# A pipelined attention that turns its probabilities one step earlier, and a compression that walks one row half after the other

## The chip, the cores and the metric

The kernel runs on one core of a Trainium2 chip. Its engines work side by side and wait for one another through semaphores: TensorE (PE in the profile, its weight loads PEld) multiplies matrices, VectorE (DVE) and ScalarE (ACT) compute on elements, GpSimd (POOL) and SyncE (SP) hardly matter here. The metric is device time in microseconds, the median of several runs. The profile comes from one execution, taken by the hardware profiler.

## The reference, cut to what matters

The program computes a first block (a recurrent token mixer and 32 experts) and then, from its output, a second block of two layers. Each layer of the second block holds the three attentions that the change touches:

```python
for l in range(DEPTH_2):
    h = _rmsnorm(x, norm_g[l])
    z = h @ w_in[l]
    o_a = _nsa(...) * silu(nsa_silu)            # compressed + selected + window attention, gated
    o_b = _fox(...) * silu(fox_silu)            # attention with a forget bias on the scores
    o_m = _memory_xattn(...) * silu(mem_silu)   # attention to 256 memory rows
    x = x + merge(o_a, o_b, o_m) @ w_out[l]
```

Each attention is softmax(q kT + bias) times v, in float32, over 512 positions. Ahead of `_nsa`, keys and values are compressed: 31 overlapping blocks of 32 positions by 64 channels go through a product with a weight of 2048 x 128, a silu, and a second small product.

## The kernel before, in words

The program is a sequence of stages. Each stage gives every engine a list of instructions and ends with a barrier of all engines, so a stage's time adds to the total. The second block's layer runs twice, as a hardware loop over two layers. The experts and the large products of the first block and of the layer are untouched.

`attention` (line 1789) is called three times a layer: for NSA with 32 units, for the forget attention (tiles named `fox_`) with 16, for the memory attention (`mem_`) with 8. A unit is a block of 128 queries against n keys for two heads (two lanes, one in partitions 0 to 63 and one in 64 to 127; in the memory attention two query blocks). In the first two n is 128, 256, 384 and 512 in turn: in NSA each size comes twice in a row, once for each of two key sets (`ksT`, `kwT`), and eight units make one output, in fox four. In the memory attention n is always 256 and two units make an output. Each unit passes seven pieces:

- `score` (TensorE, line 1804): products of queries and keys into one of two pairs of PSUM banks, then the mask product; in fox two products more for the bias. It waits until the exponentials of the unit two before have read that pair.
- `maximum` (VectorE, line 1878): row maxima and their negation.
- `exponentials` (ScalarE, line 1852): two activations with row sums.
- `normalise` (VectorE, line 1884): reciprocal, in NSA a gate, and two multiplications.
- `turn_probs` (TensorE, line 1815): transposes of the probabilities into a single pair of banks, which `turned_out` must have emptied.
- `turned_out` (ScalarE, line 1861): the copy of the transposes to `pT`.
- `values` (TensorE, line 1824): products of the transposed probabilities and the values; at an output's first unit in NSA also four products with the compressed part.

When an output is complete, VectorE multiplies it by its silu (line 1905). The order on each engine is fixed by three loops over t (lines 1842, 1868 and 1896), one for each engine; nothing else schedules.

`compress` (line 1679) computes, for keys (i = 0) and values (i = 1), sums over 32 positions l for two heads g. Head g stands in partitions 64 g to 64 g + 63 and has its own bank of PSUM. Each product has a weight of 64 x 128 and 31 moving columns, and as float32 it is two load and two multiply instructions: 128 of each for each i.

Of the kernel before, what the change touches and what calls it, by code (L numbers as in the profile page):

```python
# [1678 lines left out]
def compress(nc, ps, T, L, Z):  # L1679

    with stage(nc, "pe_t", "pe_out", "blk", "hid", "sg", "silu", "two", "two_out", "dve_step") as (
            block, pe_t, pe_out, blk, hid, sg, silu, two, two_out, dve_step):
        S = T["s"]

        @block.tensor
        def _(pe):
            for i in range(2):
                last = pe.transpose(ps[:, 0, i * 32:(i + 1) * 32], L["pe"][:, i, :, :].rearrange("p g d -> p (g d)"), S("ident")[0:32, 0:32])
            last.then_inc(pe_t, 1)
            for i in range(2):  # L1690
                pe.wait_ge(blk, i + 1)
                for l in range(32):
                    for g in range(2):
                        last = pe.matmul(ps[:, 1 + 2 * i + g, 0:NCMP], L["cw1"][i][g * HS:(g + 1) * HS, l, :],
                                         Z["blk"][g * HS:(g + 1) * HS, i, l, 0:NCMP], start=(l == 0), stop=(l == 31))
                last.then_inc(hid, 1)
            pe.wait_ge(silu, 2)
            for g in range(2):
                pe.matmul(ps[0:32, 5, g * HS:(g + 1) * HS], Z["hid"][:, 0, g, :], L["cw2"][:, 0, :], start=True, stop=True)
                for o in range(4):  # L1700
                    last = pe.matmul(ps[32 * o:32 * o + 32, 6, g * HS:(g + 1) * HS], Z["hid"][:, 1, g, :], L["cw2"][:, 1, :],
                                     start=True, stop=True)
            last.then_inc(two, 1)

        @block.vector
        def _(dve):
            done = Chain(dve, dve_step)
            done(dve.memset(Z["hid"][:, :, :, :], 0.0))
            dve.wait_ge(pe_out, 1)
            for i, src in enumerate((Z["kcT"], Z["vcT"])):  # L1710
                v = src[:, :].rearrange("p (n s) -> p s n", s=16)
                dve.tensor_tensor(Z["blk"][:, i, 0:16, 0:NCMP], v[:, :, 0:NCMP], bc(Z["peT"][:, i, 0:16], 2, NCMP), ALU.add)
                dve.tensor_tensor(Z["blk"][:, i, 16:32, 0:NCMP], v[:, :, 1:NCMP + 1], bc(Z["peT"][:, i, 16:32], 2, NCMP),
                                  ALU.add).then_inc(blk, 1)
            for i in range(2):
                dve.wait_ge(sg, i + 1)
                dve.tensor_tensor(Z["hid"][:, i, :, 0:NCMP], ps[:, 1 + 2 * i:3 + 2 * i, 0:NCMP],
                                  Z["hsg"][:, i, :, 0:NCMP], ALU.mult).then_inc(silu, 1)

        @block.scalar  # L1720
        def _(act):
            act.wait_ge(pe_t, 1)
            act.activation(Z["peT"][:, :, :], ps[:, 0, 0:64].rearrange("p (i l) -> p i l", i=2), ACT.Copy).then_inc(pe_out, 1)
            for i in range(2):
                act.wait_ge(hid, i + 1)
                act.activation(Z["hsg"][:, i, :, 0:NCMP], ps[:, 1 + 2 * i:3 + 2 * i, 0:NCMP],
                               ACT.Sigmoid).then_inc(sg, 1)
            act.wait_ge(two, 1)
            act.activation(Z["kcr"][:, :], ps[0:32, 5, 0:P], ACT.Copy).then_inc(two_out, 1)
            act.activation(Z["vc"][:, :], ps[:, 6, 0:P], ACT.Copy).then_inc(two_out, 1)  # L1730
            act.wait_ge(two_out, 2)
# [57 lines left out]
def attention(nc, ps, T, Z, units, outs):  # L1789
# [3 lines left out]
    with stage(nc, "scores", "top", "expd", "normed", "pt", "pt_out", "pv", "o_out", "dve_step") as (  # L1793
            block, scores, top, expd, normed, pt, pt_out, pv, o_out, dve_step):
        n = len(units)
        ends = {u["out"]: i for i, u in enumerate(units)}
# [4 lines left out]
        @block.tensor  # L1801
        def _(pe):
            def score(i):
                u = units[i]
                banks = [ps[:, (i % 2) * 2 + x, :] for x in range(2)]
                if i >= 2:
                    pe.wait_ge(expd, 2 * (i - 1))
                jobs = [[(lane["q"], lane["k"], 0, u["n"])] + lane["extra"] for lane in u["lanes"]]
                for e in range(len(jobs[0])):
                    for x in range(2):  # L1810
                        a, b, lo, hi = jobs[x][e]
                        mm = pe.matmul(banks[x][:, lo:hi], a, b, start=(e == 0), stop=(e == len(jobs[0]) - 1))
                mm.then_inc(scores, 1)

            def turn_probs(i):
                pe.wait_ge(normed, i + 1)
                if i >= 1:
                    pe.wait_ge(pt_out, i)
                for x in range(2):
                    for b in range(units[i]["n"] // P):  # L1820
                        mm = pe.transpose(ps[:, 4 + x, b * P:(b + 1) * P], Z["p"][:, i % NB, x, b * P:(b + 1) * P], S("ident"))
                mm.then_inc(pt, 1)

            def values(i):
                u = units[i]
                nk = u["n"] // P
                if starts[u["out"]] == i:
                    if u["out"] >= 2:
                        pe.wait_ge(o_out, u["out"] - 1)
                    for o, a, b in outs[u["out"]]["first"]:  # L1830
                        pe.matmul(o, a, b, start=True, stop=False)
                pe.wait_ge(pt_out, i + 1)
                for b in range(nk):
                    if u["joint"] is not None:
                        mm = pe.matmul(u["joint"], u["lanes"][0]["v"][b], Z["pT"][:, i % 2, :, b * P:(b + 1) * P], start=(b == 0), stop=(b == nk - 1))
                        continue
                    for x, lane in enumerate(u["lanes"]):
                        mm = pe.matmul(lane["o"], lane["v"][b], Z["pT"][:, i % 2, x, b * P:(b + 1) * P],
                                       start=(lane["start"] and b == 0), stop=(lane["stop"] and b == nk - 1))
                mm.then_inc(pv, 1)  # L1840

            for t in range(n + 3):
                if t < n:
                    score(t)
                if 0 <= t - 2 < n:
                    turn_probs(t - 2)
                if t >= 3:
                    values(t - 3)

        @block.scalar  # L1850
        def _(act):
            def exponentials(i):
                u = units[i]
                act.wait_ge(top, i + 1)
                if i >= NB:
                    act.wait_ge(pt, i - NB + 1)
                for x in range(2):
                    act.activation(Z["p"][:, i % NB, x, 0:u["n"]], ps[:, (i % 2) * 2 + x, 0:u["n"]], ACT.Exp, bias=Z["nm"][:, i % 4, x:x + 1],
                                   accum_out=Z["sum"][:, i % 4, x:x + 1]).then_inc(expd, 1)

            def turned_out(i):
                u = units[i]
                act.wait_ge(pt, i + 1)
                if i >= 2:
                    act.wait_ge(pv, i - 1)
                act.activation(Z["pT"][:, i % 2, :, 0:u["n"]], ps[:, 4:6, 0:u["n"]], ACT.Copy).then_inc(pt_out, 1)

            for t in range(n + 2):
                if t < n:
                    exponentials(t)  # L1870
                if t >= 2:
                    turned_out(t - 2)

        @block.vector
        def _(dve):
            done = Chain(dve, dve_step)

            def maximum(i):
                u = units[i]
                dve.wait_ge(scores, i + 1)  # L1880
                done(dve.tensor_reduce(Z["mx"][:, i % 4, :], ps[:, (i % 2) * 2:(i % 2) * 2 + 2, 0:u["n"]], AX_X, ALU.max))
                dve.tensor_scalar(Z["nm"][:, i % 4, :], Z["mx"][:, i % 4, :], -1.0, None, ALU.mult).then_inc(top, 1)
# [10 lines left out]
                    mm = dve.tensor_scalar(p, p, rs[:, x:x + 1], None, ALU.mult)  # L1893
                mm.then_inc(normed, 1)

            for t in range(n + 4):
                if 0 <= t - 1 < n:
                    normalise(t - 1)
                if t < n:
                    maximum(t)  # L1900
                i = t - 4
                if i >= 0 and ends[units[i]["out"]] == i:
                    dve.wait_ge(pv, i + 1)
                    o = outs[units[i]["out"]]
                    dve.tensor_tensor(o["to"], o["from"], o["silu"], ALU.mult).then_inc(o_out, 1)


# [660 lines left out]
```

## Time and profile before

| what | value |
|---|---|
| median of 3 runs | 4879.33 us (4878.64 to 4882.52) |
| the profiled execution | 4879.33 us, span 4877.3 us |
| TensorE busy, loads | 3650.7 us (75%), 2371.4 us (49%) |
| VectorE, ScalarE busy | 1704.8 us (35%), 1038.7 us (21%) |
| TensorE's mean granted clock | 0.854 of full speed |

The granted clock has two levels, 0.5 (1.2 GHz) and 1.0 (2.4 GHz); a value between them is the mean over a stretch. Busy times of different engines overlap. Times in the rows count from the start of the span. A wait is put down to the engine that released it.

### The profile page before, as it was taken

What the parts mean: (1) busy time and instruction counts of PE and PEld (TensorE: products, weight loads), DVE (VectorE), ACT (ScalarE), POOL (GpSimd) and SP (SyncE); (2) the same over time, 40 slices, a digit from 0 to 9 for tenths busy, and PEclk for the clock granted to TensorE, in tenths of its full rate; (3) what the DMA queues carried; (4) which work ended last, traced back from release to release, by engine and by line L of the source; (5) the groups of instructions that cost most, each with busy time, mean ns of one, the idle gap of its engine ahead of it and who ended that gap; (6) DMA issues with size and microseconds to landing.
All of it is one profiled execution on the core that took longest, in us unless ns stands there. A gap on an engine that the chain in (4) does not pass through costs nothing. (4 is left out here: it accounts for less than half of the span.)

```text
span 4877.3 us, 55361 instructions
## 1 busy us (share of the span) xinstructions
PE 3650.7 (75%) x20583; PEld 2371.4 (49%) x20584; DVE 1704.8 (35%) x2770; ACT 1038.7 (21%) x1828; POOL 94.6 (2%) x183
## 2 busy tenths in 40 slices
PE   4985757575733999899999918947579569576597
PEld 1545747575732323233333306844458458544486
DVE  5315555555532111011111152245533232445432
ACT  1112121212110111111111112314332223133321
POOL 0000000000000000000000100000000000000000
PEclk8997878787865999999999959958689789677898
DMA  8140000000025698999887932220022123200131
GB/s 317 50 174 14 1 1 1 1 1 1 1 82 191 230 393 334 400 397 385 314 323 284 352 112 90 78 36 1 1 79 77 55 95 102 39 1 1 61 95 52
DMA packets 237078, 636.80 MB, mean 131 GB/s; under 512 B 27124, under 2 KB 56564, under 8 KB 235860
## 3 DMA queue, kind: packets, MB, share of 16 engines
q1 hardware_dynamic: 219618, 586.83, 33.4%
q10 hardware_dynamic: 11044, 26.07, 1.5%
q0 software_dynamic: 6224, 21.24, 1.4%
q8 instruction: 133, 2.18, 0.2%
q14 instruction: 59, 0.48, 0.0%
HBM read 593.97 MB, written 40.11 MB: 130 GB/s over the span
## 5 line engine op out<-in xcount | busy, mean ns | idle before, releaser
L1188 PE MATMUL ps<-raw,ex_xT 128*64 128x512 f32 x3072 | 704.9, 603 | 31.7 <-DMA raw<-in_w_dram 31.4
L1188 PEld LDWEIGHTS ps<-raw,ex_xT 128*64 128x64 f32 x3072 | 206.0, 137 | 437.0 <-issue 366.7
L1279 DVE TENSOR_SCALAR ex_gl<-ps 128x256 f32<-128x256 f32 x96 | 40.8, 425 | 1038.6 <-PE ps L1188 1038.6
L1188 PE MATMUL ps<-raw,ex_aT 128*64 128x512 f32 x1536 | 353.2, 597 | 13.8 <-DMA raw<-in_w_dram 12.5
L1188 PEld LDWEIGHTS ps<-raw,ex_aT 128*64 128x64 f32 x1536 | 104.1, 136 | 217.5 <-issue 185.1
L1503 PE MATMUL ps<-zhi,hh_z 128*128 128x512 f32 (+1 forms) x448 | 170.0, 380 | 27.8 <-DVE zlo L1572 27.8
L2008 PE MATMUL ps<-uhi,u_hh 128*128 128x512 f32 x384 | 151.2, 394 | 49.9 <-DVE ulo L2054 49.9
L663 PE MATMUL ps<-unit_x,unit_m 128*128 128x128 f32 x960 | 153.8, 313 | 45.9 <-DVE unit_xt L763 31.3
L1572 DVE TENSOR_TENSOR zlo<-oT,zhi 128x1024 fp32r<-128x1024 f32 (+1 forms) x72 | 84.5, 1174 | 267.0 <-ACT zhi L1540 266.5
L672 PE MATMUL ps<-unit_xt,unit_y 128*128 128x128 f32 x960 | 177.6, 282 | 0.0
L2054 DVE TENSOR_TENSOR ulo<-oT,uhi 128x2048 fp32r<-128x2048 f32 x36 | 82.6, 2293 | 256.3 <-ACT uhi L2031 256.3
L1504 PE MATMUL ps<-zlo,hh_z 128*128 128x512 f32 (+1 forms) x448 | 169.6, 379 | 0.0
L1505 PE MATMUL ps<-zhi,hl_z 128*128 128x512 f32 (+1 forms) x448 | 169.3, 378 | 0.0
L663 PEld LDWEIGHTS ps<-unit_x,unit_m 128*128 128x128 f32 x960 | 134.8, 219 | 59.8 <-issue 39.0
L718 ACT ACTIVATE unit_y<-ps 128x512 f32<-128x512 f32 x120 | 71.7, 597 | 422.8 <-PE ps L663 422.8
L670 PE MATMUL ps<-unit_y,unit_xt 128*128 128x128 f32 x768 | 154.7, 285 | 0.0
L2009 PE MATMUL ps<-ulo,u_hh 128*128 128x512 f32 x384 | 150.8, 393 | 0.0
L2010 PE MATMUL ps<-uhi,u_hl 128*128 128x512 f32 x384 | 150.7, 392 | 0.0
L422 PE MATMUL ps<-hT,modb 128*128 128x512 f32 x320 | 142.6, 601 | 8.1 <-DMA modb<-in_w_in_dram 8.1
L672 PEld LDWEIGHTS ps<-unit_xt,unit_y 128*128 128x128 f32 x960 | 145.2, 198 | 0.0
L761 DVE COPY_PREDICATED unit_x<-mixing,ps 128x512 f32<-128x512 uint32 x96 | 70.4, 733 | 194.3 <-PE ps L672 194.3
L2031 ACT ACTIVATE uhi<-oT 128x2048 fp32r<-128x2048 f32 x36 | 69.0, 1916 | 292.3 <-PE ps L2010 270.3
(566 smaller groups left out, 6479.5 us busy)
## 6 DMA issues: line engine op xcount, KB each, us to landing
raw<-in_w_dram SPq DMA_DIRECT2D x384, 1024.0 KB, 18.3
oT<-in_w_in_dram SPq DMA_DIRECT2D x72, 512.0 KB, 3.6
mT<-in_w_ada_dram SPq DMA_DIRECT2D x12, 2048.0 KB, 17.7
oT<-in_w_in_dram SPq DMA_DIRECT2D x24, 1024.0 KB, 5.2
expert_out<-none SPq DMA_DIRECT2D x4, 4096.0 KB, 28.3
expert_out<-ex_yrow ACTq DMA_DIRECT2D x98, 128.0 KB, 6.3
modb<-in_w_in_dram SPq DMA_DIRECT2D x10, 1024.0 KB, 5.1
oT<-in_w_mem_kv_dram SPq DMA_DIRECT2D x8, 1024.0 KB, 7.2
```

The lines of the kernel that those rows point to most:

```text
L422: last = pe.matmul(bank[2 * (j % 2)][:, :], ring[j // 2 % nb][:, k, at:at + P], hT[:, k, 0:SEQ], start=(k == 0), stop=(k == KD - 1))
L663: last = pe.matmul(ps[:, 4 * d + 1, u * P:(u + 1) * P], W["m"][:, d, u, 256:384], W["x"][:, d, u, :], start=True, stop=True)
L670: pe.matmul(ps[:, 4 * d + 2, u * P:(u + 1) * P], W["xt"][:, d, u, :], W["y"][:, d, u, :], start=True, stop=True)
L672: last = pe.matmul(ps[:, 4 * d + 3, u * P:(u + 1) * P], W["y"][:, d, u, :], W["xt"][:, d, u, :], start=True, stop=True)
L1188: mm = pe.matmul(o, x, M["raw"][:, slot, k, h * 512:(h + 1) * 512], start=(s >= 8 and kk == 0), stop=(kk == 7))
L1503: pe.matmul(o, x_hi, w_hi, start=(kk == 0), stop=False)
L1504: pe.matmul(o, x_hi, w_lo, start=False, stop=False)
L1505: last = pe.matmul(o, x_lo, w_hi, start=False, stop=(kk == KD - 1))
L1572: dve.tensor_tensor(lo[q % nh][cut], raw[q % nr][cut], hi[q % nh][cut].bitcast(F32), ALU.subtract).then_inc(lo_done, 1)
L2008: pe.matmul(o, xh[:, kk, at], hi[q % nh][:, k, :], start=(part != 1 and k == 0), stop=False)
L2009: pe.matmul(o, xh[:, kk, at], lo[q % nh][:, k, :], start=False, stop=False)
L2010: mm = pe.matmul(o, xl[:, kk, at], hi[q % nh][:, k, :], start=False, stop=(kk == last_k))
```

## The change

In `compress` the two inner loops change places. In `attention` each engine's loop is written anew: relative to the scores, transposes, copies and values come one step earlier, and VectorE takes the maximum of the next unit ahead of the normalisation of the one before. Instructions, tiles, buffers and semaphores stay.

```diff
                 pe.wait_ge(blk, i + 1)
-                for l in range(32):
-                    for g in range(2):
+                for g in range(2):
+                    for l in range(32):
                         last = pe.matmul(ps[:, 1 + 2 * i + g, 0:NCMP], L["cw1"][i][g * HS:(g + 1) * HS, l, :],
                                          Z["blk"][g * HS:(g + 1) * HS, i, l, 0:NCMP], start=(l == 0), stop=(l == 31))
...
-            for t in range(n + 3):
-                if t < n:
-                    score(t)
-                if 0 <= t - 2 < n:
-                    turn_probs(t - 2)
-                if t >= 3:
-                    values(t - 3)
+            score(0)
+            score(1)
+            turn_probs(0)
+            for i in range(n):
+                if i + 2 < n:
+                    score(i + 2)
+                if i + 1 < n:
+                    turn_probs(i + 1)
+                values(i)
...
-            for t in range(n + 2):
-                if t < n:
-                    exponentials(t)
-                if t >= 2:
-                    turned_out(t - 2)
+            exponentials(0)
+            exponentials(1)
+            turned_out(0)
+            for i in range(n):
+                if i + 2 < n:
+                    exponentials(i + 2)
+                if i + 1 < n:
+                    turned_out(i + 1)
...
-            for t in range(n + 4):
-                if 0 <= t - 1 < n:
-                    normalise(t - 1)
-                if t < n:
-                    maximum(t)
-                i = t - 4
-                if i >= 0 and ends[units[i]["out"]] == i:
+            maximum(0)
+            maximum(1)
+            normalise(0)
+            for i, u in enumerate(units):
+                if i + 2 < n:
+                    maximum(i + 2)
+                if i + 1 < n:
+                    normalise(i + 1)
+                if ends[u["out"]] == i:
                     dve.wait_ge(pv, i + 1)
```

The start of the NSA stage on TensorE, in the kernel before. `ksT,qT` and `kwT,qT` with `mask` are scores, `small,nsa_p` transposes, `cpT,vc` the compressed part and `nsa_pT,z` values:

```order
L1812 MATMUL ps<-ksT,qT 128x128 x2
L1812 MATMUL ps<-mask 128x128 x2
L1812 MATMUL ps<-kwT,qT 128x128 x2
L1812 MATMUL ps<-mask 128x128 x2
L1812 MATMUL ps<-ksT,qT 128x256 x2
L1812 MATMUL ps<-mask 128x128 x2
L1821 MATMUL ps<-small,nsa_p 128x128 x2
L1812 MATMUL ps<-kwT,qT 128x256 x2
L1812 MATMUL ps<-mask 128x128 x2
L1821 MATMUL ps<-small,nsa_p 128x128 x2
L1831 MATMUL ps<-cpT,vc 64x512 x2
L1838 MATMUL ps<-nsa_pT,z 64x128 x2
```

The same place in the changed kernel:

```order
L1812 MATMUL ps<-ksT,qT 128x128 x2
L1812 MATMUL ps<-mask 128x128 x2
L1812 MATMUL ps<-kwT,qT 128x128 x2
L1812 MATMUL ps<-mask 128x128 x2
L1821 MATMUL ps<-small,nsa_p 128x128 x2
L1812 MATMUL ps<-ksT,qT 128x256 x2
L1812 MATMUL ps<-mask 128x128 x2
L1821 MATMUL ps<-small,nsa_p 128x128 x2
L1831 MATMUL ps<-cpT,vc 64x512 x2
L1838 MATMUL ps<-nsa_pT,z 64x128 x2
```

The first unit's transposes moved from behind the third unit's scores to behind the second's, and all later transposes and values with them.

The start of the NSA stage on VectorE, in the kernel before (`nsa_mx` and `nsa_nm` are the maximum, the rest is the normalisation):

```order
L1881 TENSOR_REDUCE nsa_mx<-ps 128x2
L1882 TENSOR_SCALAR nsa_nm<-nsa_mx 128x2
L1888 RECIPROCAL nsa_rs<-nsa_sum 128x2
L1890 TENSOR_TENSOR nsa_rs<-nsa_rs,gate 128x2
L1893 TENSOR_SCALAR nsa_p<-nsa_p,nsa_rs 128x128 x2
L1881 TENSOR_REDUCE nsa_mx<-ps 128x2
L1882 TENSOR_SCALAR nsa_nm<-nsa_mx 128x2
```

And in the changed kernel (five lines further down in the file):

```order
L1886 TENSOR_REDUCE nsa_mx<-ps 128x2
L1887 TENSOR_SCALAR nsa_nm<-nsa_mx 128x2
L1886 TENSOR_REDUCE nsa_mx<-ps 128x2
L1887 TENSOR_SCALAR nsa_nm<-nsa_mx 128x2
L1893 RECIPROCAL nsa_rs<-nsa_sum 128x2
L1895 TENSOR_TENSOR nsa_rs<-nsa_rs,gate 128x2
L1898 TENSOR_SCALAR nsa_p<-nsa_p,nsa_rs 128x128 x2
```

The second unit's maximum moved ahead of the first unit's normalisation; from there on maximum and normalisation alternate in both kernels, but the normalisation is one unit older than the maximum ahead of it.

## Rows read from the trace of the kernel before

**Rows 1.** Windows over the changed stages, layer one (us, then busy by engine, clock, DMA)

```profile
3298.40:3415.20 116.80, 95.60 (x688) 59.03 (x688) 64.34 (x196) 55.34 (x160) 0.00 (x0) 0.88 0.00 1
3458.80:3525.30 66.50, 57.04 (x400) 41.02 (x400) 31.42 (x84) 29.07 (x81) 0.00 (x0) 0.77 0.00 1
3542.30:3570.70 28.40, 20.68 (x96) 15.71 (x96) 15.16 (x44) 13.58 (x41) 0.00 (x0) 0.94 0.00 1
3238.50:3271.00 32.50, 28.97 (x278) 28.49 (x278) 4.29 (x7) 1.10 (x5) 0.00 (x0) 0.50 0.01 1
```

**Rows 2.** Waits in the NSA stage (us in total, times, longest)

```profile
ACT nsa_p L1858 <- DVE nsa_nm L1882: 57.0, 32, 3.9
```

**Rows 3.** Timeline of NSA, two units with n = 384 (start, us, engine, line)

```profile
3340.30 0.58 ACT L1858 ACTIVATE nsa_p<-ps,nsa_nm 128x384 f32<-128x384 f32 x1 [1.88 <-DVE nsa_nm L1882]
...
3341.57 0.17 DVE L1888 RECIPROCAL nsa_rs<-nsa_sum 128x2 f32<-128x2 f32 x1 [1.30 <-ACT nsa_p L1858]
...
3342.63 0.95 DVE L1881 TENSOR_REDUCE nsa_mx<-ps 128x2 f32<-128x768 f32 x1
...
3343.82 0.58 ACT L1858 ACTIVATE nsa_p<-ps,nsa_nm 128x384 f32<-128x384 f32 x1 [1.80 <-DVE nsa_nm L1882]
```

**Rows 4.** The same timeline, TensorE at granted 1.0

```profile
3347.58 0.30 PEld L1812 LDWEIGHTS ps<-kwT,qT 64*128 64x128 f32 x4 [0.17 <-issue]
...
3348.64 0.44 PE L1812 MATMUL ps<-mask 128*128 128x128 f32 x2
...
3351.76 0.30 PEld L1812 LDWEIGHTS ps<-ksT,qT 64*128 64x128 f32 x4 [0.17 <-issue]
...
3352.18 0.44 PE L1812 MATMUL ps<-mask 128*128 128x128 f32 x2
...
3356.59 0.48 DVE L1893 TENSOR_SCALAR nsa_p<-nsa_p,nsa_rs 128x128 f32<-128x128 f32 x2
...
3357.18 0.86 PEld L1821 LDWEIGHTS ps<-small,nsa_p 128*128 128x128 f32 x8 [0.35 <-DVE nsa_p L1893]
...
3358.21 0.85 PEld L1838 LDWEIGHTS ps<-nsa_pT,z 128*64 128x64 f32 x16 [0.17 <-issue]
...
3360.11 0.20 PEld L1821 LDWEIGHTS ps<-small,nsa_p 128*128 128x128 f32 x2
...
3360.47 0.85 PEld L1838 LDWEIGHTS ps<-nsa_pT,z 128*64 128x64 f32 x16 [0.17 <-issue]
```

**Rows 5.** The same timeline and its end, TensorE at granted 0.5

```profile
3343.69 0.51 PEld L1812 LDWEIGHTS ps<-ksT,qT 64*128 64x128 f32 x4 [0.33 <-issue]
...
3345.70 0.69 PE L1812 MATMUL ps<-mask 128*128 128x128 f32 x2
...
3407.80 1.57 PEld L1821 LDWEIGHTS ps<-small,nsa_p 128*128 128x128 f32 x8 [2.69 <-issue]
...
3409.70 1.15 PEld L1838 LDWEIGHTS ps<-nsa_pT,z 128*64 128x64 f32 x12 [0.33 <-issue]
```

**Rows 6.** Timeline of fox, scores with n = 512

```profile
3511.83 0.30 PEld L1812 LDWEIGHTS ps<-fkT,fqT 64*128 64x128 f32 x4 [0.17 <-issue]
...
3513.34 0.44 PE L1812 MATMUL ps<-mask 128*128 128x128 f32 x2
```

**Rows 7.** Windows over the first 44 us of NSA

```profile
3298.40:3315.50 17.10, 15.54 (x55) 7.88 (x56) 7.95 (x30) 5.93 (x23) 0.00 (x0) 0.50 0.00 1
3315.60:3342.80 27.20, 21.77 (x180) 13.88 (x181) 16.45 (x51) 13.78 (x40) 0.00 (x0) 1.00 0.01 1
```

**Rows 8.** Timeline, loads of the compression and of the stage behind it

```profile
3241.24 13.73 PEld L1694 LDWEIGHTS ps<-cp_blk,oT 64*128 64x128 f32 x128 [2.43 <-DVE cp_blk L1713]
...
3276.54 7.94 PEld L1744 LDWEIGHTS ps<-cp_kc,qT 64*128 64x128 f32 x64 [1.05 <-issue]
...
3276.54 0.93 PEld L1744 LDWEIGHTS ps<-cp_kc,qT 64*128 64x128 f32 x4 [1.05 <-issue]
...
3276.54 1.14 PEld L1744 LDWEIGHTS ps<-cp_kc,qT 64*128 64x128 f32 x5 [1.05 <-issue]
```

More of the change, by code:

```diff
@@ L1894, in normalise @@
                 mm.then_inc(normed, 1)
-            for t in range(n + 4):
-                if 0 <= t - 1 < n:
-                    normalise(t - 1)
-                if t < n:
-                    maximum(t)
-                i = t - 4
-                if i >= 0 and ends[units[i]["out"]] == i:
+            maximum(0)
[7 more added lines that the diff above has]
+                if ends[u["out"]] == i:
                     dve.wait_ge(pv, i + 1)
-                    o = outs[units[i]["out"]]
+                    o = outs[u["out"]]
                     dve.tensor_tensor(o["to"], o["from"], o["silu"], ALU.mult).then_inc(o_out, 1)
```

## The prediction

> **What bounds the kernel now.** I read four views. First the table of windows over the parts that the change touches [rows 1]: in each of two layers, a compression stage (28.97 us of TensorE work in 32.5 us), and three attention stages of 116.8, 66.5 and 28.4 us. Everything else stays word for word. No stage has a DMA share above 0.01, so they are engines and waits alone. In the attention stages TensorE is busy 95.60, 57.04 and 20.68 us, and VectorE 64.34, 31.42 and 15.16 us: neither fills the span, but their sum is far above it (159.9 against 116.8). So today they work side by side, and that is what to watch.
>
> Then the waits [rows 2]: in the first attention stage (NSA, 32 units) ScalarE waited 57.0 us for VectorE's negated maximum. The timeline shows the loop [rows 3]. With n = 384, ScalarE starts a unit's exponentials at 3340.30, VectorE's reciprocal starts at 3341.57 (having waited 1.30 for them), its next reduce at 3342.63, and ScalarE's next exponentials at 3343.82: 3.52 us a unit. That loop, maximum(t), exponentials(t), normalise(t), maximum(t+1), paces large units, since the old order puts normalise(t-1) ahead of maximum(t). TensorE is outside it: its transposes belong to unit t-2 and need nothing of unit t-1.
>
> **The change in attention.** I call a unit's pieces S (scores), M (maximum and negation), E (exponentials), N (normalise), T (transposes), O (copy out), V (values). TensorE before: S(t), T(t-2), V(t-3); now: S(t), T(t-1), V(t-2). VectorE before: N(t-1), M(t); now: M(t), N(t-1). ScalarE: E(t), O(t-2) becomes E(t), O(t-1). No instruction is added or removed; two more waits come into a ring. T(t-1) waits for N(t-1). N(t-1) stands behind M(t) on VectorE, and M(t) waits for S(t), which TensorE issues just before T(t-1). Behind the waiting T(t-1) stand V(t-2) and S(t+1), and VectorE's M(t+1) waits for that S(t+1). So each unit costs S + M + N + T + V in a row, TensorE idle during M and N, and VectorE idle during the rest. E falls out of the ring: E(t) begins after M(t) and runs beside N(t-1) and T(t-1). O(t-1) also runs beside V(t-2) and S(t+1). The output multiply waits for V(i) and runs beside S(i+3): no cost.
>
> Durations at TensorE's higher clock [rows 4]. S with n = 512: its first load starts at 3347.58, its mask product ends at 3348.64 + 0.44 = 3349.08, so 1.50. With n = 128: 3351.76 to 3352.18 + 0.44, so 0.86. The four sizes 128, 256, 384, 512 are evenly spaced and occur equally often, so I take the mean of the ends, 1.18. T from its first load to V's: 1.03 with eight transposes (3357.18 to 3358.21), 0.36 with two (3360.11 to 3360.47), mean 0.70. V has as many column passes behind T; I take the same 0.70. TensorE together: 2.58 a unit. VectorE in NSA: 64.34 busy [rows 1] less four output multiplies of about 0.7, so 61.6 over 32 units, 1.93, and five gaps of about 0.04 between its instructions (the reciprocal at 3341.57 and the reduce at 3342.63 bound them): 2.12. Handoffs: N ends at 3356.59 + 0.48 = 3357.07 and T's load starts 0.11 later [rows 4]; S to M I estimate at 0.04. A unit: 2.58 + 2.12 + 0.15 = 4.85.
> - NSA: 32 x 4.85 = 155.2, the first products of each output (estimate 5, four sets of four at about 1.2) and 1 for the end: 161.4, against 116.8: +44.6.
> - Forget attention (fox): S at n = 512 is 3511.83 to 3513.34 + 0.44 = 1.95 [rows 6], 1.3 times NSA's, so TensorE 1.18 x 1.3 + 1.40 = 2.93. VectorE (31.42 - 2.7) / 16 = 1.79 and 0.16 of gaps. A unit 5.03, the stage 16 x 5.03 + 1 = 81.5 against 66.5: +15.0.
> - Memory attention: TensorE at most 20.68 / 8 = 2.59, VectorE (15.16 - 2.7) / 8 = 1.56 and 0.15, handoffs 0.15: 4.45, the stage 36.6 against 28.4: +8.2.
>
> Sum per layer with TensorE always at 2.4 GHz: +67.8.
>
> **The clock.** TensorE will stand idle for M + N in every unit, where now it mostly works. At the lower level (1.2 GHz) S with n = 512 takes 3343.69 to 3345.70 + 0.69 = 2.70, 1.8 times 1.50, and eight transposes 3407.80 to 3409.70 = 1.90, 1.84 times 1.03 [rows 5]. All TensorE work at that level would add 0.8 of it: 0.8 x 2.58 x 32 + 4 = 70 in NSA, 0.8 x 2.93 x 16 = 37.5 in fox, 0.8 x 2.59 x 8 = 16.6 in memory, 124 per layer. The ends are thus 0 and +124. Which part? The first 17.1 us of NSA (small units) ran at 0.50 throughout although TensorE was busy 15.54 of them; the next 27.2 us at 1.00 [rows 7]. With waits added the small units (n = 128 and 256, 37% of TensorE's work: 0.86 + 0.72 and 1.07 + 1.16 of 10.32 for the four sizes) should be at the low level always. For large units and fox the nearest row is fox itself, granted 0.77 [rows 1], that is 46% of the time at the low level, or about 37% of the units (a unit there is longer). NSA: 0.37 + 0.63 x 0.37 = 0.60 of 70, so 42; fox 0.37 of 37.5, so 14; memory was at 0.94, and I take 0.21, so 3.5. Sum: +59 per layer, a choice near the middle of 0 and 124.
>
> **The compression.** The products of row halves g = 0 and g = 1 alternated; now 64 instructions of one half (32 products, two instructions each) come before the 64 of the other. The loads of one block (128 instructions, two blocks in a layer) take 13.73 us, 0.107 each and 27.5 together [rows 8], at granted 0.50 [rows 1]. What one half does by itself stands in the stage behind it, whose products have the same load of 64 rows by 128 columns and run eight instructions of one half, then eight of the other [rows 8]: the first four loads (one half) take 0.93, the first five 1.14, so 0.21 each. Two alternating halves therefore each run at 0.21, side by side. Four runs of 64 at 0.213 are 54.5 us. Some overlap remains where halves change: there 64 instructions at 0.213 would be 13.6 and took 8.0, so 7 changes hid 5.6, 0.8 each. Three changes here: 54.5 - 2.4 = 52.1, against 27.5: +24.6 per layer. Bounds: 0 (the other half's work is pulled forward anyway) and +27. The clock is already at the low level and can't fall.
>
> The Trainium skill (TensorE: Matmul & The Clock Gate, Part 3) states a 64-deep window from which weight loads of another row group are pulled ahead of running matmuls. By that depth the second half's loads could be drawn beside the first half's and the reordering would be nearly free. The rows show only 0.8 us hidden at a change, so I put it down as a rival.
>
> **Sum.** The profiled execution took 4879.33 us (span 4877.3), which is also the median. Per layer 67.8 + 59 + 24.6 = 151.7; two layers 303: 4879 + 303 = 5183. Fill and drain lose one step of three; I leave up to 2 us for that.
>
> **Rivals.**
> - A, the clock holds at the upper level: 4879 + 2 x 92.4 = 5064. For: 27.2 us of NSA at 1.00 with TensorE busy 21.77. Against: a TensorE idle of some 2.3 us (M, N and the handoffs) in every unit is new.
> - B, it falls to the low level in all three stages: 4879 + 2 x (92.4 + 124) = 5312. For: the first 17.1 us. Against: T, V and S now come as one dense block, which may lift it again.
> - C, the compression costs nothing: 5183 - 49 = 5134. For: the alternation is restored if TensorE looks far enough ahead. Against: [rows 8].
> - D, faster: TensorE passes a waiting T(t-1) and does S(t+1) first. It decides in my ring: if S(t+1) begins before T(t-1), VectorE never waits for TensorE, E is out of the loop (which the old order had in it), and TensorE's busy time is the bound: 95.6, 57.0 and 20.7 plus 2 each, 33 us less per layer than the three stages of [rows 1], and the compression free by the same power: 4879 - 66 = 4813. For: M ahead of N does take E off VectorE's loop. Against: nothing in the trace starts on TensorE out of order while a transpose waits. The same page of the Trainium skill says that matmuls stay in program order, and only loads move.
>
> **How the numbers follow.** Forecast (mixed clock, compression paid) 0.58, A 0.14, B 0.10, C 0.14, D 0.04. The likeliest gives 5183. A range of 5070 to 5270 leaves out D, most of B and the edge of A. A change under 0.2% (10 us) can't be told from none here. Slower by more than that in all cases but D: 0.95; within it 0.01 (D and costs cancelling); faster 0.04.
>
> **What would show it.** In the profile after: VectorE's reduce waiting for the mask product in nearly every unit (32, 16, 8 per layer), the transposes waiting for VectorE's multiply and no longer for ScalarE's copy; ScalarE's wait for the maximum longer. Stages of about 203, 95 and 40 us, with a granted clock of 0.6 to 0.75 in NSA. The compression's two blocks some 26 us each instead of 13.8. Wrong if the transposes still wait for the copy, if NSA is under 165 us, or if the blocks stay under 15 us.

## The result and the profile after

The changed kernel takes 5196.34 us (median of 4 runs, 5194.78 to 5201.53), before 4880.93 on the same chip. The ratio is 1.0648, 95% interval 1.0629 to 1.0667: slower by some 315 us, against a forecast of 5183 us.

The table of windows over the same stages of layer one, in the changed kernel (us, busy time by engine, granted clock, DMA share, GB/s):

```profile
3323.60:3528.30 204.70, 138.45 (x688) 83.17 (x688) 63.74 (x196) 58.55 (x160) 0.00 (x0) 0.63 0.00 1
3571.90:3680.10 108.20, 78.47 (x400) 52.73 (x400) 30.71 (x84) 30.54 (x81) 0.00 (x0) 0.56 0.00 1
3697.20:3732.70 35.50, 21.19 (x96) 15.55 (x96) 15.12 (x44) 14.22 (x41) 0.00 (x0) 0.94 0.00 1
3238.90:3296.50 57.60, 53.79 (x278) 53.31 (x278) 4.28 (x7) 1.09 (x5) 0.00 (x0) 0.50 0.00 1
```

They answer to [rows 1] one by one. VectorE's work is the same (63.74 us against 64.34), but NSA takes 204.7 us where it took 116.8, fox 108.2 where it took 66.5, memory 35.5 where it took 28.4. The granted clock fell from 0.88 to 0.63 in NSA and from 0.77 to 0.56 in fox, and stayed at 0.94 in memory. The compression's window is 57.6 us where it was 32.5, at 0.50 as before. Measured from the first score to the end of the last output multiply, the stages of layer one are 204.6, 108.2 and 35.4 us and those of layer two 207.7, 104.9 and 35.4. The sum of all differences is 322.5 us; the profiled span grew from 4877.3 to 5199.1, by 321.8, so in sum the rest of the program did not move by more than 1 us.

The waits in the NSA stage (total us, times, longest), to be held against [rows 2]:

```profile
DVE nsa_mx L1886 <- PE ps L1812: 129.6, 32, 5.6
ACT nsa_p L1860 <- DVE nsa_nm L1887: 110.9, 32, 4.8
...
PE ps L1821 <- DVE nsa_p L1898: 65.3, 31, 2.7
```

Both directions are there in nearly every unit: VectorE's maximum waits for TensorE's scores 32 times of 32, TensorE's transposes wait for VectorE's normalisation 31 times. Before, the same list had these lines:

```profile
DVE nsa_rs L1888 <- ACT nsa_p L1858: 36.5, 32, 1.5
...
PE ps L1821 <- ACT nsa_pT L1866: 19.5, 16, 2.5
DVE nsa_mx L1881 <- PE ps L1812: 10.5, 6, 5.6
```

The 16 waits of the transposes were for ScalarE's copy, and the maximum waited for scores only 6 times. ScalarE waits for the maximum 110.9 us instead of 57.0, but nobody is late for it.

One turn of the ring, from the timeline (start, us, engine, line), where units of 384 and 512 meet:

```profile
3406.80 0.69 PE L1812 MATMUL ps<-mask 128*128 128x128 f32 x2
...
3407.52 1.23 DVE L1886 TENSOR_REDUCE nsa_mx<-ps 128x2 f32<-128x1024 f32 x1 [5.31 <-PE ps L1812]
...
3408.86 0.16 DVE L1893 RECIPROCAL nsa_rs<-nsa_sum 128x2 f32<-128x2 f32 x1
...
3408.99 0.69 ACT L1860 ACTIVATE nsa_p<-ps,nsa_nm 128x512 f32<-128x512 f32 x1 [4.33 <-DVE nsa_nm L1887]
...
3409.25 0.75 DVE L1898 TENSOR_SCALAR nsa_p<-nsa_p,nsa_rs 128x384 f32<-128x384 f32 x2
...
3410.05 1.54 PE L1821 MATMUL ps<-small,nsa_p 128*128 128x128 f32 x6 [2.57 <-DVE nsa_p L1898]
...
3411.52 1.55 PE L1838 MATMUL ps<-nsa_pT,z 128*64 128x128 f32 x12
...
3413.00 0.51 PEld L1812 LDWEIGHTS ps<-kwT,qT 64*128 64x128 f32 x4 [0.33 <-issue]
```

The mask product of S ends at 3407.49 and the reduce starts at 3407.52. The reciprocal of the unit before follows at 3408.86, its multiplications at 3409.25; they end at 3410.00, and only then, at 3410.05, do the transposes start, then V at 3411.52, then S of the next unit at 3413.00. The exponentials start at 3408.99 beside it all. TensorE stood idle 2.57 us. It is all at the lower clock: the six transposes take 1.47 us up to the first product of V.

### The profile page after: what moved, and what is told of

Same layout as the page of the kernel before. It is cut to its first block and busy times, and to the rows that moved or that the text cites. A ratio compares the mean times of both kernels' runs of the same rounds, so it can differ in the third digit from the quotient of the medians.

```text
span 5199.1 us, 55361 instructions
## 1 busy us (share of the span) xinstructions
PE 3825.4 (74%) x20583; PEld 2488.2 (48%) x20584; DVE 1702.0 (33%) x2770; ACT 1048.9 (20%) x1828; POOL 95.6 (2%) x183
## 5 line engine op out<-in xcount | busy, mean ns | idle before, releaser
L1188 PEld LDWEIGHTS ps<-raw,ex_xT 128*64 128x64 f32 x3072 | 204.7, 137 | 441.0 <-issue 363.5
L1821 PE MATMUL ps<-small,nsa_p 128*128 128x128 f32 x320 | 74.8, 389 | 130.6 <-DVE nsa_p L1898 130.6
L1886 DVE TENSOR_REDUCE nsa_mx<-ps 128x2 f32<-128x256 f32 (+3 forms) x64 | 52.8, 824 | 261.9 <-PE ps L1812 261.9
```

Source lines behind the costliest of these rows:

```text
L1188: mm = pe.matmul(o, x, M["raw"][:, slot, k, h * 512:(h + 1) * 512], start=(s >= 8 and kk == 0), stop=(kk == 7))
```

## The experiments

**The compression by itself.**

```diff
-                for l in range(32):
-                    for g in range(2):
+                for g in range(2):
+                    for l in range(32):
```

> The kernel before with the compression's two loops exchanged and nothing else. My theory (one half of the rows runs at 0.21 us an instruction, and only about 0.8 us of the next half's work is drawn in at a change): each of the two blocks of a layer takes some 26 us instead of 13.7, 24.6 more a layer, 49 in all, 4930 us, ratio 1.010. Rival (TensorE looks far enough ahead to run the halves side by side again): 4881 us, ratio 1.000, blocks of 13.7. The granted clock in the blocks stays 0.50 in both.

Measured: 4932.51 us against 4882.99, ratio 1.0103 (1.0086 to 1.0119), +49.5. The window over both blocks of this kernel:

```profile
3238.50:3291.00 52.50, 52.33 (x256) 52.20 (x256) 1.94 (x3) 0.35 (x2) 0.00 (x0) 0.50 0.00 1
```

52.5 us, as the first theory had it, at granted 0.50. The rival C falls.

**Runs of eight products.** It tests how much of the other half's work is drawn in at a change.

```diff
-                for l in range(32):
-                    for g in range(2):
+                for c in range(0, 32, 8):
+                    for g in range(2):
+                        for l in range(c, c + 8):
```

> The kernel before; in the compression eight products (16 instructions) of one half of the rows, then eight of the other. Theory (0.213 us an instruction in one half, 0.8 us hidden at each change): 16 runs of 3.41 less 15 x 0.8 = 42.5 us for the two blocks, against 27.5 alternating and 52.2 with runs of 64. Rival (TensorE looks up to 64 instructions ahead): 27 to 30 us. A third (nothing hidden at a change, the 0.8 came from something else): 54.5 us.

Measured: 4913.56 us (one execution, before 4882.02). The loads of the two blocks (start, us, with all between them):

```profile
3242.72 20.95 PEld L1695 LDWEIGHTS ps<-cp_blk,oT 64*128 64x128 f32 x125 [2.41 <-DVE cp_blk L1714]
...
3264.01 21.00 PEld L1695 LDWEIGHTS ps<-cp_blk,cw 64*128 64x128 f32 x125
```

From 3242.72 to 3285.01 plus the last product is 42.4 us, against 42.5 expected. Series of 8 instructions (the stage behind the compression), of 16 (this run) and of 64 (the changed kernel) now lie on one line: each instruction of a half costs 0.213 us, each change of half hides 0.8 us. In the changed kernel the two long rows are

```profile
3241.65 25.91 PEld L1694 LDWEIGHTS ps<-cp_blk,oT 64*128 64x128 f32 x125 [2.43 <-DVE cp_blk L1713]
...
3267.90 25.96 PEld L1694 LDWEIGHTS ps<-cp_blk,cw 64*128 64x128 f32 x125
```

and it is 52.2 us from the first to the last.

**The attention by itself.** The changed kernel, with the old loops in the compression.

```diff
-                for g in range(2):
-                    for l in range(32):
+                for l in range(32):
+                    for g in range(2):
```

> The changed kernel with the compression as before. Theory: the two parts add, so 5196 - 49 = 5147 us, ratio 1.054, with attention stages as in the changed kernel (about 205, 108 and 35 us). Rival (part of the attention's loss comes from what the longer compression does to TensorE's clock ahead of it): under 5130 us.

Measured: 5156.06 us, ratio 1.0560 (1.0543 to 1.0578), +273. The windows over its three stages:

```profile
3297.60:3503.30 205.70, 139.49 (x688) 81.83 (x688) 63.78 (x196) 58.64 (x160) 0.00 (x0) 0.63 0.00 1
3546.90:3655.00 108.10, 78.38 (x400) 52.70 (x400) 30.71 (x84) 30.57 (x81) 0.00 (x0) 0.56 0.00 1
3672.20:3707.60 35.40, 21.18 (x96) 15.52 (x96) 15.10 (x44) 14.18 (x41) 0.00 (x0) 0.94 0.00 1
```

They are those of the changed kernel's layer one within 1 us. 1.0103 and 1.0560 make 1.0663 together, inside the interval of the whole. The median is 9 us above what I expected and the opposite way from the rival: the long compression does nothing to the clock of what follows (0.63, 0.56 and 0.94 with and without it).

**Only the early transposes.** TensorE and ScalarE as in the changed kernel, VectorE as before.

```diff
-            for t in range(n + 3):
-                if t < n:
-                    score(t)
-                if 0 <= t - 2 < n:
-                    turn_probs(t - 2)
-                if t >= 3:
-                    values(t - 3)
+            score(0)
+            score(1)
+            turn_probs(0)
+            for i in range(n):
+                if i + 2 < n:
+                    score(i + 2)
+                if i + 1 < n:
+                    turn_probs(i + 1)
+                values(i)
...
```

> The kernel before; TensorE and ScalarE have the changed order (transposes of unit t-1, values of t-2), VectorE keeps normalisation ahead of maximum. Theory: T(t-1) waits for N(t-1), but N(t-1) no longer stands behind a maximum that needs S(t); S(t+1) is ready before VectorE gets to M(t+1). The pace stays that of the loop maximum, exponentials, normalisation: 4870 to 4910 us. Rival (TensorE's wait for N(t-1) lets its clock fall and the scores come late): 4980 us or more.

Measured: 4875.90 us, ratio 0.9980 (0.9969 to 0.9992): at the edge of what can be told from nothing. Its NSA waits and windows:

```profile
ACT nsa_p L1860 <- DVE nsa_nm L1887: 58.6, 32, 3.5
DVE nsa_rs L1893 <- ACT nsa_p L1860: 36.5, 32, 1.5
PEld ps L1821 <- DVE nsa_p L1898: 25.8, 26, 2.5
```

```profile
3304.40:3422.50 118.10, 95.33 (x688) 59.88 (x688) 64.56 (x196) 55.34 (x160) 0.00 (x0) 0.90 0.00 1
3465.30:3529.60 64.30, 54.73 (x400) 38.68 (x400) 31.40 (x84) 29.03 (x81) 0.00 (x0) 0.82 0.00 1
```

The stages are 118.1 and 64.3 us (116.8 and 66.5 before), and VectorE's 36.5 us of waiting for the exponentials is there as in the kernel before, so the pace is still that of maximum, exponentials, normalisation. The transposes' loads do wait for the normalisation, 26 times, and it costs nothing here: the normalisation no longer stands behind a maximum that needs TensorE's next scores.

**Only VectorE's order.**

```diff
             for t in range(n + 4):
-                if 0 <= t - 1 < n:
-                    normalise(t - 1)
                 if t < n:
                     maximum(t)
+                if 0 <= t - 1 < n:
+                    normalise(t - 1)
```

> The kernel before; only VectorE takes the maximum of unit t ahead of the normalisation of unit t-1, TensorE and ScalarE keep their order. Theory (the ring S, M, N, T, V needs both the early maximum and the early transposes): no ring, since the transposes belong to unit t-2, whose normalisation is already done. The exponentials fall out of VectorE's loop, and the next loop over two units, scores, maximum, exponentials, copy out, transposes, values (about 5.7 us, 2.9 a unit in NSA against 3.0 measured over eight units), is hardly shorter: 4850 to 4885 us. Rival (the early maximum is the brake by itself, as VectorE then waits for TensorE in each unit): 5000 us or more.

Measured: 4836.42 us, ratio 0.9907 (0.9890 to 0.9923), 47 us faster and below the range I gave. Windows and NSA waits:

```profile
3299.20:3401.20 102.00, 90.39 (x688) 56.37 (x688) 63.41 (x196) 55.36 (x160) 0.00 (x0) 0.92 0.00 1
3445.60:3505.60 60.00, 51.34 (x400) 37.13 (x400) 30.26 (x84) 29.18 (x81) 0.00 (x0) 0.85 0.00 1
```

```profile
ACT nsa_p L1858 <- DVE nsa_nm L1882: 43.1, 32, 4.5
DVE nsa_mx L1881 <- PE ps L1812: 33.9, 29, 5.6
```

The wait for the exponentials is gone from VectorE's list. The maximum waits for TensorE, 29 times, and still the stage is 102.0 us: the wait by itself costs nothing if TensorE isn't waiting in turn. What I had wrong was the old pace. An output of eight NSA units took 27.05 us (its multiplies end at 3337.69 and 3364.74), 3.38 a unit and not 3.0; the new one takes 23.2, 2.9 a unit, the pace that I had estimated for the next loop. So the two halves of the attention change give -47 and -7 us alone (the second hardly more than nothing) and +273 together: the loss is in the ring, which needs both.

**The idle filled.** Two products more, whose result is overwritten, stand ahead of the transposes' wait.

```diff
             def turn_probs(i):
-                pe.wait_ge(normed, i + 1)
                 if i >= 1:
                     pe.wait_ge(pt_out, i)
+                for x in range(2):
+                    pe.matmul(ps[:, 4 + x, :], S("ident"), Z["z"][:, 0, 0:512], start=True, stop=True)
+                pe.wait_ge(normed, i + 1)
```

> The changed kernel; while TensorE would wait for the normalisation it computes two products more (128 x 128 with 512 columns, float32) into the banks that the transposes overwrite at once, so that it is hardly idle. The order and the ring stay. They take 0.85 us at 2.4 GHz and 1.7 at 1.2, less than the idle time of about 2.1 a unit. Theory (that the clock falls for want of work is the part of the loss that I put at 59 us a layer, and more in fox): granted clock near 1.0 in the stages but for their first microseconds, stages of about 163, 83 and 36 us in place of 205, 108 and 35, in all 5060 to 5080 us. Rival (the lower clock doesn't depend on these idle stretches, or comes with the dense blocks): no gain or a loss, 5190 us or more.

Measured: 5058.40 us, ratio 1.0358 (1.0341 to 1.0376): more work, and 138 us faster than the changed kernel. Its windows, and a unit of its timeline:

```profile
3331.90:3489.40 157.50, 144.84 (x816) 74.77 (x816) 63.68 (x196) 58.60 (x160) 0.00 (x0) 0.98 0.00 1
3532.40:3613.40 81.00, 76.44 (x464) 43.79 (x464) 30.69 (x84) 30.54 (x81) 0.00 (x0) 0.96 0.00 1
3630.60:3666.10 35.50, 34.74 (x128) 21.87 (x128) 15.10 (x44) 14.21 (x41) 0.00 (x0) 0.94 0.00 1
```

```profile
3401.72 1.93 PE L1819 MATMUL ps<-z,small 128*128 128x512 f32 x4
...
3401.93 1.23 DVE L1888 TENSOR_REDUCE nsa_mx<-ps 128x2 f32<-128x1024 f32 x1 [3.21 <-PE ps L1812]
...
3403.65 0.88 DVE L1900 TENSOR_SCALAR nsa_p<-nsa_p,nsa_rs 128x512 f32<-128x512 f32 x2
...
3404.59 0.85 PEld L1823 LDWEIGHTS ps<-small,nsa_p 128*128 128x128 f32 x8 [1.76 <-DVE nsa_p L1900]
```

The median is just under the range I gave. The clock is 0.98 in NSA and 0.96 in fox. The four filling instructions take 1.93 us, twice what I had written at that clock (a float32 product is two instructions of 0.43 us). In this unit the normalisation still ends last (3403.65 + 0.88 = 3404.53, and the transposes start at 3404.59), and so it is in 23 of the 32; in the n = 128 units and the last one the filling ends last, by 1.9 us in the first, 2.6 in the last and at most 0.33 in the others. Up to 6 us of this NSA stage are thus the filling's own, and by the same reading up to 5 of fox's. Stages are 157.5, 81.0 and 35.5 us in layer one and 157.7, 81.1 and 35.5 in layer two. So the clock's share of the loss is at least 47 and 50 us in NSA and 27 and 24 in fox, and nothing in memory: about 148 of 322. (The profiled span fell by 137 only. The other 11 us lie outside these stages, 8 of them ahead of the compression, whose loads start at 3249.87 and not at 3241.65.) The kernel before was never at 1.0 everywhere either, so this is the price against a held clock, which is how the forecast had it.

**A faster version.** VectorE's new order, TensorE's old, and ScalarE's copy ahead of the exponentials:

```diff
             for t in range(n + 2):
-                if t < n:
-                    exponentials(t)
                 if t >= 2:
                     turned_out(t - 2)
+                if t < n:
+                    exponentials(t)
...
```

> The kernel before with VectorE's maximum ahead of the normalisation, and ScalarE's copy of the transposes of unit t-2 ahead of the exponentials of unit t; TensorE's order stays. Theory: neither the exponentials in VectorE's loop nor the copy behind the exponentials holds TensorE, so attention comes near TensorE's own 2.6 us a unit in NSA (3.0 to 3.65 now): stages of about 95, 58 and 24 us, 35 less a layer, 4810 us, ratio 0.986. Rival (TensorE is the bound already, or the copy waits for transposes and delays the exponentials, which delay the scores two units on): 4870 us or more.

Measured: 4791.94 us, ratio 0.9813 (0.9797 to 0.9830): faster than both kernels, by 90 us against the one before and by 404 against the changed one, and 18 below what I expected. VectorE's order alone had given 47 of the 90. The stages are 92.0, 51.8 and 22.1 us in layer one, where the theory had 95, 58 and 24. Its windows, NSA in two pieces:

```profile
3298.50:3316.00 17.50, 17.28 (x76) 9.25 (x77) 9.24 (x33) 7.98 (x28) 0.00 (x0) 0.61 0.01 2
3316.00:3390.50 74.50, 70.66 (x614) 46.16 (x612) 53.84 (x164) 49.07 (x132) 0.00 (x0) 1.00 0.01 1
3434.70:3486.50 51.80, 47.02 (x400) 33.52 (x400) 30.26 (x84) 29.95 (x81) 0.00 (x0) 0.93 0.01 1
3503.70:3525.80 22.10, 20.24 (x96) 15.77 (x96) 14.78 (x44) 13.55 (x41) 0.00 (x0) 0.93 0.00 1
```

From 3316 on TensorE is busy 70.66 of 74.5 us at full clock: it is the bound, with 20.94 us for eight units (outputs end at 3331.68, 3352.63, 3373.57), 2.62 a unit with the first products of the output in it; my sum had 2.58 without them. The first 17.5 us are at 0.61.

**Warm start.** Can that first stretch be had cheaper?

```diff
+            for x in range(4):
+                pe.matmul(ps[:, 4 + x % 2, :], S("ident"), Z["z"][:, 0, 0:512], start=True, stop=True)
             for t in range(n + 3):
```

> The kernel of the run before this one (maximum first, copy first, TensorE's order as before), and at the start of each attention stage four products of 128 x 128 with 512 columns whose result is overwritten: 3.4 us at 1.2 GHz. Theory: the first output of NSA takes 33.2 us where the next take 20.9, fox's 23.5 against 11.5, since the stage starts at the lower clock and small units don't raise it; dense work at the start does, so each stage wins back more than it pays: 10 to 25 us less in all six, 4770 to 4782 us. Rival (the slow start is filling of the pipeline, or the clock falls again at once with the small units): 4792 + 6 x 3.4 = 4812 us.

Measured: 4808.50 us, ratio 0.9849 (0.9832 to 0.9865): 17 us slower than the run before, near the rival's 4812, though not for its reasons (the clock did not fall again, the window below shows it). The theory of the clock held, its price did not. The first loads of the filling, and the first window after it:

```profile
3305.12 0.50 PEld L1843 LDWEIGHTS ps<-z,small 128*128 128x128 f32 x2 [2.51 <-issue]
...
3306.14 0.34 PEld L1843 LDWEIGHTS ps<-z,small 128*128 128x128 f32 x1 [0.52 <-issue]
...
3306.99 0.34 PEld L1843 LDWEIGHTS ps<-z,small 128*128 128x128 f32 x1 [0.52 <-issue]
```

```profile
3310.00:3314.00 4.00, 3.23 (x21) 1.87 (x20) 2.00 (x8) 1.59 (x8) 0.00 (x0) 1.00 0.00 0
```

The scores now begin at granted 1.00, and the stages from there take 87.7, 49.0 and 21.1 us in both layers (92.0, 51.8, 22.1 and 94.5, 51.7, 22.1 before), 18.6 us less in all. But at the lower clock an instruction of 512 columns takes 0.85 us and four products are eight of them, not four (the last ones already ran at the higher clock): from 3305.12 to the first score at 3310.58 it is 5.4 us in each of six stages, 32.6 in all. The net is +14, measured +17.

## Why the prediction was right, and where it was not

- **The ring S, M, N, T, V: right.** The waits show it, both halves of it alone are harmless, and its size at full clock (the filled kernel, which holds up to 6 and 5 us of filling in NSA and fox) is at most 157.5, 81.0 and 35.5 us where I had 161.4, 81.5 and 36.6. Over the old stages that is +40.7, +14.5 and +7.1 against +44.6, +15.0 and +8.2 a layer. Memory's was high because I took all of TensorE's busy time as its share (a unit takes 4.09 us, not 4.45). Two of my sums are off by rounding: 155.2, 5 and 1 make 161.2, and the terms of a layer as printed make 151.4 and not 151.7.
- **The compression: right**, +24.7 a layer against +24.6. The evidence was one neighbouring stage whose eight-instruction runs gave both the rate and the overlap. The depth of 64 that the Trainium skill (TensorE: Matmul & The Clock Gate, Part 3) gives for pulling loads ahead buys no more here than the 0.8 us at a change.
- **The clock: it fell as forecast, its size was off.** I had +59 a layer: 42 in NSA, 14 in fox, 3.5 in memory. Measured are at least 47 and 50, 27 and 24, and 0. The step that failed is "For large units and fox the nearest row is fox itself, granted 0.77": that row was of a TensorE with 57 of 66.5 us busy, and I gave it to one that is idle for 27% of the stage even at the lower clock (78.47 of 108.2 us busy). By the granted 0.63 and 0.56 the lower level held for 74% of the time in NSA and 88% in fox; of TensorE's busy time in layer one it was 85% and 94%, where I had 60% and 37% of its work. In fox's layer one the transposes of all four n = 512 units ran at the lower level. In the other direction, small units were not always low: in NSA's second output those with n = 128 ran theirs at the higher one. The price of 0.8 us more for each us of work was, if anything, too high, as 85% of 70 us would be 60, more than the 47 to 50 measured and the up to 6 us of filling together. Memory, whose idle share is larger than fox's (21.19 of 35.5 us busy), stayed at 0.94, so the idle share alone doesn't order the stages. What does order them stays open.
- **The sum** came within 13 us partly by luck: against the filled kernel the ring was 5.5 a layer too high, the clock some 14 too low, and taking the filling out would enlarge both. NSA shows it best: I had 203 us and it took 204.6, with the ring too high and the clock too low; fox (95 against 108.2) and memory (40 against 35.4) missed on either side. In the profiled executions the forecast of +303 stands against +322, in the medians against +315.
- **Rival A** had the right price for its case (5064; the filled kernel took 5058, up to 22 us of it the filling's own) and was not what happened, **B** was an upper end (NSA under it would have been 231 us, and it took 204.6), **C** and **D** are refuted: the blocks took 52.2 us for 27.4, and no score passed a waiting transpose in the 32 units of NSA. What D said of VectorE's loop was real, though: with TensorE's order left alone it was worth 47 us.
- Filling and draining: I left up to 2 us; no run isolates it.

## What to carry to other kernels

An order on one engine is judged only together with the others': draw the ring "A waits for B, B's instruction stands behind one that waits for A", and if one closes within one unit, the engines take turns and the unit costs their sum. In these runs one unit of slack on one side was enough: an early maximum with late transposes won 47 us, early transposes with the old maximum were as fast as before, and both early cost 273. The best order had the maximum ahead, the transposes a step later and the copy ahead of the exponentials. Where products that use half the rows come in a long series, alternate the halves: here 27.4 us against 52.2.

## What the runs showed that I had not expected

- Work added to an idle TensorE made a kernel 2.7% faster (5196 to 5058 us), since the granted clock rose from 0.63 to 0.98 in NSA and from 0.56 to 0.96 in fox. Four such products ahead of each stage of the fastest kernel cost more than they gave back (4792 to 4809 us).
- TensorE was busy 52.33 of 52.5 us in the compression, and the granted clock stayed at 0.50.
- In a series on one half of the rows, an instruction pair of 31 columns takes 0.213 us at 1.2 GHz, twice the 0.107 of alternating halves, and some 0.8 us is hidden at a change whether the series is 8, 16 or 64 load instructions long.
